# Two half products instead of one: splitting the eight-matmul products of the next block between the picks of this one

## The chip, the cores and the metric

One core of one Trainium2 chip runs the whole program. The metric is the time of one execution in device microseconds (us); lower is better. Engines are named as in the profile: PE multiplies matrices, DVE does vector work, ACT does activation functions and scaled copies, POOL issues the gathers, SP issues the other loads and stores.

## The reference

One encoder layer for 1,280 tokens of 1,024 numbers in float32: a recurrent and convolutional mixer, cross attention over 256 memory tokens, and a retrieval layer that takes 128 rows of two expert tables for each token. The time is in the last one:

```python
def peer(x, g_peer, w_pq, sub_keys, u_tab, v_tab):
    ...
    s = jnp.einsum('thpk,hpnk->thpn', q, sub_keys).astype(jnp.float32)
    sv, si = lax.top_k(s, PEER_TOPK)
    cand = (sv[:, :, 0, :, None] + sv[:, :, 1, None, :]).reshape(T, N_PEER_HEADS, PEER_TOPK * PEER_TOPK)
    ...
    cv, ci = lax.top_k(cand, PEER_TOPK)
    eidx = jnp.take_along_axis(cand_idx, ci, axis=-1)
    gate = jax.nn.softmax(cv, axis=-1)
    ...
    def block(args):
        xb, idx, g = args
        ub = jnp.take(u_tab, idx, axis=0)
        vb = jnp.take(v_tab, idx, axis=0)
        act = jax.nn.gelu(jnp.einsum('td,tkd->tk', xb, ub).astype(jnp.float32)) * g
        return jnp.einsum('tk,tkd->td', act.astype(xb.dtype), vb)
```

Before it stands `x + CrossAttn(RMSNorm(x), RMSNorm(mem))` with four heads, and after it a final RMSNorm.

## The kernel before

The tokens are ten blocks of 128, one token to a partition. The first 860 us or so are the mixer and the preparation of weights; nothing of that is touched. Then comes, block after block, a **walk** over the block's 128 **picks**. Pick k is the k-th expert of each of the 128 tokens: one gather of 128 rows of 2,048 float32 numbers (1.0486 MB), the u row and the v row side by side, into one of eight ring slots (slot k mod 8).

Each pick passes through five engines. POOL issues the gather (L508) once the slot is free. DVE forms the dot product of the u row with the token (L949). ACT applies gelu and the gate (L674, L676) and, for six of eight slots, writes the result on a diagonal (L681). PE multiplies diagonal and v row into the block's sum, two matmuls (L1353), which frees the slot. For slots 1 and 5 DVE adds the v row itself, two picks later (L963), and that frees the slot. So a slot comes free only when PE or DVE has done its pick, and POOL takes the slots strictly in order.

Between the picks of block b the engines do the attention and the choice of experts for block b + 1. Every engine walks the same picks, and a table says before which pick each step stands: `STEADY` (L113, blocks 1 to 8), `SECOND` (while block 0 is walked) and `FIRST` (block 0 itself, with no walk beside most of it). The helper `upto(turn)` does the picks up to that number, then the step follows. The steps and their names in the table:

- `norm`: ACT scales, PE turns the tile, DVE multiplies (L1079, L1081).
- `sc`: PE's two score products of eight matmuls each (L1387), into banks 6 and 7. `soft`: DVE's maxima (L1085) once both are done, ACT's exponentials (L717), DVE's division (L1088, L1090), PE's transposes (L1381), ACT's copy (L721).
- `xo`: two products; `x2`: DVE adds them to the tokens (L1094), ACT and DVE take the norm (L660 to L664, L1096), PE copies the tokens into the sum (L1398).
- `tr`: PE's transposes, DVE's scaling (L1099), PE's second transposes, ACT's copy to `H` (L726).
- `q`: four products, one for each pair of heads. `top`, `cand`, `expert`: DVE's choice for that pair (top16 from L984, cand_top from L1001, experts from L1038); ACT's exponential of the gates stands at `expert` (L734). `top` waits for its product.

A step that waits holds the picks behind it on its own engine. The next block's gathers need the choice to be finished; SP's load of the next tokens and its store of the result follow the same signals.

Of the kernel before, what the change touches and what calls it, by code (L numbers as in the profile page):

```python
# [24 lines left out]
KD = D // P  # L25
# [79 lines left out]
def dve_rank(k):  # L105
# [4 lines left out]
PE_PICKS, DVE_PICKS = GROUPS * len(BY_PE), GROUPS * len(BY_DVE)  # L110


STEADY = dict(norm=18, sc=(22, 27), soft=32, xo=(38, 43), x2=48, tr=53, q=(58, 68, 80, 92),  # L113
              top=(64, 78, 92, 106), cand=(69, 83, 97, 111), expert=(73, 87, 101, 115))


FIRST = dict(norm=18, sc=(24, 30), soft=36, xo=(42, 48), x2=54, tr=60, q=(66, 3, 9, 15),
             top=(72, 9, 18, 27), cand=(75, 12, 21, 30), expert=(78, 15, 24, 33))
# [5 lines left out]
              q=(84, 90, 96, 102), top=(90, 99, 108, 117), cand=(93, 102, 111, 120),  # L124
              expert=(96, 105, 114, 123))
# [18 lines left out]
def build(nc, a):  # L144
# [11 lines left out]
    with ctx:  # L156
# [13 lines left out]
        at = [0]  # L170
# [56 lines left out]
        H0, XC, AC, BC = (piece(D) for _ in range(4))  # L227
# [12 lines left out]
        qk = QK.rearrange("p (k n) -> p k n", k=KD)  # L240
        vo = VO.rearrange("p (k n) -> p k n", k=KD)
        wp = [w.rearrange("p (k n) -> p k n", k=KD) for w in (WPA, WPB)]
# [7 lines left out]
        def bank(b, n=1):  # L250
            return ps[:, b * BANK:(b + n) * BANK]
# [271 lines left out]
        def _(act):  # L523
# [184 lines left out]
            def attend(b, par, upto, at):  # L708

                upto(at["norm"])  # L710
                if type(b) is not int:
                    act.wait_ge(y_store, 16 * b - 16)
                front_norm(b, x1_load, ss1, rs1, xa_norm, 16 * b + 16)
                upto(at["soft"])
                act.wait_ge(mx_ready, b + 1)
                for h in range(NH):
                    ins = act.activation(BC[:, h * NMEM:(h + 1) * NMEM], PF[1][:, h * NMEM:(h + 1) * NMEM],  # L717
                                         ACT.Exp, bias=nmx[:, h:h + 1], accum_out=sme[:, h:h + 1])
                ins.then_inc(p_ready, 1)
                act.wait_ge(pt_done, b + 1)  # L720
                act.activation(AC, PF[0], ACT.Copy).then_inc(pt_ready, 1)  # L721
                upto(at["x2"])
                front_norm(b, x2_ready, ss2, rs2, xp_norm, b + 1)
                upto(at["tr"])
                act.wait_ge(t3_done, b + 1)
                act.activation(H[par], PF[1], ACT.Copy).then_inc(h_ready, 1)  # L726

# [20 lines left out]
            upto = walker(0, 0)  # L748
# [4 lines left out]
            with act.Fori(0, (NB - 2) // 2) as pair:  # L753
                for par in (1, 0):
                    b = pair * 2 + (2 - par)
                    upto = walker(b, par)
# [438 lines left out]
        def _(t):  # L1195
# [111 lines left out]
            w = None  # L1307
# [71 lines left out]
            def transposes(dst, src):  # L1379
                for k in range(KD):  # L1380
                    ins = t.transpose(dst[:, k * P:(k + 1) * P], src[:, k * P:(k + 1) * P], ident[:, :])  # L1381
                return ins

            def product(ends, dst, lhs, w, half):

                for k in range(KD):
                    ins = t.matmul(dst, lhs[:, k * P:(k + 1) * P], w[:, k, half * BANK:(half + 1) * BANK],  # L1387
                                   start=k == 0, stop=k == KD - 1)
                if ends is not None:
                    ins.then_inc(ends, 1)  # L1390
# [19 lines left out]
            def attend(b, par, upto, at):  # L1410

                upto(at["norm"])
                t.wait_ge(xa_norm, b + 1)
                transposes(PF[0], AC).then_inc(t1_done, 1)
                upto(at["sc"][0])
                t.wait_ge(h1_ready, b + 1)
                t.wait_ge(qk_load, 16 if type(b) is int else 32)
                product(None, bank(6), BC, qk, 0)
                upto(at["sc"][1])
                product(sc_done, bank(7), BC, qk, 1)  # L1420
                upto(at["soft"])
                t.wait_ge(pn_ready, b + 1)
                transposes(PF[0], BC).then_inc(pt_done, 1)
                upto(at["xo"][0])
                t.wait_ge(pt_ready, b + 1)
                t.wait_ge(vo_load, 16 if type(b) is int else 32)
                product(None, bank(6), AC, vo, 0)
                upto(at["xo"][1])
                product(xo_done, bank(7), AC, vo, 1)
                upto(at["x2"])  # L1430
                keep_x2(b, par)
                upto(at["tr"])
                t.wait_ge(xp_norm, b + 1)
                transposes(PF[0], AC).then_inc(t2_done, 1)
                t.wait_ge(h2_ready, b + 1)
                transposes(PF[1], BC).then_inc(t3_done, 1)

            def score(b, upto, at, lo, hi):

                for q in range(lo, hi):  # L1440
                    upto(at["q"][q])
                    if type(b) is int and b == 0:
                        t.wait_ge(wpa_load if q < 2 else wpb_load, 16)
                    if q == 2:
                        t.wait_ge(h_ready, b + 1)
                    product(s_done, bank(4 + q), BC, wp[q // 2], q % 2)

            def mixer():

# [98 lines left out]
```

## Time and profile before

| | |
|---|---|
| median of three runs | 4320.66 us (4314.53 to 4324.39) |
| the profiled execution, its time | 4324.86 us |
| the profiled execution, its span | 4322.9 us |
| PE busy | 3435.0 us, 79% |
| DVE busy | 3005.0 us, 70% |
| ACT busy | 1597.7 us, 37% |
| POOL busy | 1575.8 us, 36% |
| gathers | 1280, and 1377.92 MB on the queue that carries them |

The span is from the first instruction to the last; the time is about 2 us longer. Busy shares are means over stages that differ: in the mixer the DMA queues carry 28 to 200 GB/s, in the walks about 400. What a step is worth must be read from the stretch of one block between the rows that wait for DMA.

### The profile page before, as it was taken

The page shows a single profiled execution, that of the slowest core. Times are in us where ns is not written, and L with a number is a line of the kernel's source. Part 1 is how long each engine was busy: PE and PEld are TensorE (multiplying, and loading weights), DVE is VectorE, ACT ScalarE, POOL GpSimd, SP SyncE. Part 2 cuts the span into 40 slices and gives each one's busy share as a digit, 9 for nine tenths or more (in the row PEclk, how much of TensorE's full clock was granted, in tenths as well). Part 3 has the DMA queues.
Part 4 walks back from the last instruction along what each step waited for, and adds up shares of the span by engine and source line. Part 5 has one row for each costly group of instructions (what it writes and reads, how often), then busy time and mean ns, then how long its engine had stood idle before and what let it go on. Part 6 is the DMA issues. An engine that isn't in the chain of part 4 may idle for free.

```text
span 4322.9 us, 37591 instructions
## 1 busy us (share of the span) xinstructions
PE 3435.0 (79%) x7676; PEld 1502.0 (35%) x7676; DVE 3005.0 (70%) x6000; ACT 1597.7 (37%) x4241; POOL 1575.8 (36%) x1485
## 2 busy tenths in 40 slices
PE   8999979878768868778877877876876886887676
PEld 4554434323323323323333333332332332332222
DVE  2347951386686886886796796696697697688665
ACT  4334241034334334334334334434333434433333
POOL 0001231124344344344444444434434444444443
PEclk9999999989889889888988988988988998988988
DMA  2002555299989999999999999999999999999998
GB/s 105 28 29 105 197 180 200 84 362 396 387 347 402 393 405 394 392 402 394 404 387 397 406 391 398 406 393 407 399 396 402 387 388 403 386 389 402 422 422 347
DMA packets 210693, 1462.86 MB, mean 338 GB/s; under 512 B 25616, under 2 KB 25744, under 8 KB 41872
## 3 DMA queue, kind: packets, MB, share of 16 engines
q0 software_dynamic: 194880, 1377.92, 78.9%
q1 hardware_dynamic: 15568, 82.43, 5.2%
q8 instruction: 61, 1.00, 0.1%
q14 instruction: 184, 1.51, 0.1%
HBM read 1424.61 MB, written 35.65 MB: 338 GB/s over the span
## 4 chain that ended last, share of the span: by engine, by line
PE 28%; DVE 27%; DMA 19%; issue 8%; ACT 4%; DVEq 3%; POOL 1%; ACTq 1%; POOLq 0%; PEldq 0%
DMA arena<-in_uv,arena 19%; PE ps L1353 15%; DVE arena L949 7%; PE ps L1387 7%; DVE arena L901 5%; DVE arena L963 3%; PE ps L1339 3%; DVE arena L1030 1%; DVE arena L1027 1%; DVE arena L1032 1%; DVE arena L987 1%; PE ps L1381 1%; DVE arena L994 1%; POOL arena L508 1%; DVE arena L988 1%
## 5 line engine op out<-in xcount | busy, mean ns | idle before, releaser
L1353 PE MATMUL ps<-arena 128*128 128x512 f32 x3840 | 2058.2, 690 | 774.0 <-ACT arena L681 772.4
L508 POOL DMA_INDIRECT arena<-in_uv,arena x1280 | 1445.1, 1129 | 1949.1 <-PE ps L1353 808.4
L949 DVE SCALAR_TENSOR_TENSOR arena<-arena 128x1024 f32<-128x1024 f32 x1280 | 1535.2, 1223 | 616.8 <-DMA arena<-in_uv,arena 606.0
L1353 PEld LDWEIGHTS ps<-arena 128*128 128x128 f32 x3840 | 820.0, 221 | 1981.3 <-ACT arena L681 1087.3
L674 ACT ACTIVATE acts<-dots 128x1 f32<-128x1 f32 x1280 | 258.3, 202 | 1864.8 <-DVE arena L949 1805.5
L1387 PE MATMUL ps<-arena 128*128 128x512 f32 x1280 | 562.1, 592 | 0.0
L681 ACT ACTIVATE arena<-ident,gated 128x128 f32<-128x128 f32 x960 | 385.7, 402 | 68.4 <-issue 2.9
L963 DVE SCALAR_TENSOR_TENSOR arena<-arena,gated 128x1024 f32<-128x1024 f32 x310 | 397.3, 1282 | 5.6 <-ACT gated L676 5.6
L1387 PEld LDWEIGHTS ps<-arena 128*128 128x128 f32 x1280 | 243.3, 190 | 306.4 <-issue 306.4
L1237 PE MATMUL ps<-arena 128*128 128x512 f32 (+1 forms) x768 | 279.7, 524 | 3.5 <-DVE arena L789 2.9
L676 ACT ACTIVATE gated<-arena,acts 128x1 f32<-128x1 f32 (+1 forms) x640 | 188.5, 295 | 65.4 <-issue 3.4
L676 ACT ACTIVATE gated<-GAT,acts 128x1 f32<-128x1 f32 (+1 forms) x640 | 188.5, 295 | 53.5
L901 DVE SCALAR_TENSOR_TENSOR arena<-arena,cols 128x1295 f32<-128x1295 f32 x120 | 200.1, 1668 | 4.2
L1237 PEld LDWEIGHTS ps<-arena 128*128 128x128 f32 x768 | 145.9, 191 | 133.6 <-issue 124.0
L432 POOL TENSOR_TENSOR arena<-arena 128x1295 f32<-128x1295 f32 (+1 forms) x12 | 35.7, 2972 | 395.6 <-ACT arena L595 381.2
L1339 PE MATMUL ps<-arena 128*128 128x512 f32 x320 | 141.9, 602 | 1.9 <-DVE arena L936 1.3
L1262 PE MATMUL ps<-arena 128*128 128x512 f32 x256 | 113.4, 601 | 6.5 <-ACT arena L606 3.3
L674 ACT ACT_TABLE_LOAD x84 | 107.8, 1283 | 1.5
L858 DVE SCALAR_TENSOR_TENSOR arena<-arena 128x1282 f32<-128x1282 f32 x8 | 12.0, 1495 | 137.0 <-ACT arena L585 137.0
L949 DVE DVE_READ_ACCUMULATOR arena<-arena 128x1 f32 x1280 | 105.4, 82 | 0.0
L611 ACT ACTIVATE arena<-ps 128x512 f32<-128x512 f32 x96 | 56.9, 596 | 102.3 <-PE ps L1267 40.4
L936 DVE SCALAR_TENSOR_TENSOR arena<-ps,small,arena 128x512 f32<-128x512 f32 x40 | 29.8, 750 | 91.2 <-PE ps L1339 87.8
(187 smaller groups left out, 2102.1 us busy)
## 6 DMA issues: line engine op xcount, KB each, us to landing
arena<-in_items SPq DMA_DIRECT2D x32, 1024.0 KB, 5.6
arena<-in_uv,arena POOLq DMA_INDIRECT x1280
qk_scratch<-arena POOLq DMA_DIRECT2D x32, 256.0 KB, 2.8
wp_scratch<-arena POOLq DMA_DIRECT2D x32, 256.0 KB, 5.4
vo_scratch<-arena POOLq DMA_DIRECT2D x32, 256.0 KB, 2.5
arena<-qk_scratch SPq DMA_DIRECT2D x2, 4096.0 KB, 14.3
arena<-vo_scratch SPq DMA_DIRECT2D x2, 4096.0 KB, 22.3
arena<-wp_scratch SPq DMA_DIRECT2D x2, 4096.0 KB, 27.7
```

The costliest lines, as they stand in the source:

```text
L508: g.indirect_dma_start(out=ring[r], out_offset=None, in_=a["uv"], in_offset=bass.IndirectOffsetOnAxis(ap=IDXC[:, k:k + 1], axis=0))\
L674: act.activation(acts[:, r:r + 1], dots[:, r:r + 1], ACT.Gelu_apprx_tanh)
L676: ins = act.activation(gated[:, r:r + 1], GAT[par][:, ds(k, 1)], ACT.Copy, scale=acts[:, r:r + 1])
L681: act.activation(diag[r], ident[:, :], ACT.Copy, scale=gated[:, r:r + 1])\
L901: ins = v.scalar_tensor_tensor(xp(c, 0, L31), ci(c, j, L31), w[j], xp(c, 0, L31), ALU.mult, ALU.add)
L949: v.scalar_tensor_tensor(out=ring[r][:, 0:D], in0=ring[r][:, 0:D], scalar=1.0, in1=H[par], op0=ALU.mult, op1=ALU.mult, accum_out=dots[:, r ...
L963: ins = v.scalar_tensor_tensor(ACCV, rows, gated[:, s:s + 1], ACCV, ALU.mult, ALU.add)
L1237: ins = t.matmul(ps[:, base + lo:base + lo + size], w[:, k * P:(k + 1) * P], hT[:, k, lo:lo + size], start=k == 0, stop=k == KD - 1)
L1262: ins = t.matmul(o, w[:, q * D + k * P:q * D + (k + 1) * P], mT[:, k, :], start=k == 0, stop=k == KD - 1)
L1339: ins = t.matmul(bank(2 + half), lhs, wo_mix[:, grp * CH + c, half * BANK:(half + 1) * BANK], start=c == 0, stop=c == CH - 1)
L1353: ins = t.matmul(ACC[par][:, half * BANK:(half + 1) * BANK], diag[r], ring[r][:, D + half * BANK:D + (half + 1) * BANK], start=False, stop ...
L1387: ins = t.matmul(dst, lhs[:, k * P:(k + 1) * P], w[:, k, half * BANK:(half + 1) * BANK], start=k == 0, stop=k == KD - 1)
```

## The change

A product of the next block is issued as four matmuls, three picks of the walk, and the other four, wherever a walk runs beside it (the tables `SECOND` and `STEADY`; with `FIRST` it stays whole). Its finish is told after the second half, as before. The second transposes of `tr` on PE and the copy to `H` on ACT stand three picks behind the first transposes. The steps of `STEADY` are spaced anew: `soft` 32 to 34, `x2` 48 to 51, `tr` 53 to 55, the first `top` 64 to 67 and the last `expert` 115 to 114. No instruction is added or dropped on PE, DVE or ACT apart from loop control.

```diff
-STEADY = dict(norm=18, sc=(22, 27), soft=32, xo=(38, 43), x2=48, tr=53, q=(58, 68, 80, 92),
-              top=(64, 78, 92, 106), cand=(69, 83, 97, 111), expert=(73, 87, 101, 115))
+STEADY = dict(norm=18, sc=(22, 28), soft=34, xo=(39, 45), x2=51, tr=55, q=(61, 73, 85, 97),
+              top=(67, 80, 93, 106), cand=(71, 84, 97, 110), expert=(75, 88, 101, 114))
...
-                upto(at["tr"])
+                upto(at["tr"] + 3)
                 act.wait_ge(t3_done, b + 1)
                 act.activation(H[par], PF[1], ACT.Copy).then_inc(h_ready, 1)
...
-            def product(ends, dst, lhs, w, half):
+            def product(ends, dst, lhs, w, half, upto, rest):
                 for k in range(KD):
+                    if k == KD // 2 and rest is not None:
+                        upto(rest)
                     ins = t.matmul(dst, lhs[:, k * P:(k + 1) * P], w[:, k, half * BANK:(half + 1) * BANK],
                                    start=k == 0, stop=k == KD - 1)
...
-                product(None, bank(6), BC, qk, 0)
+                product(None, bank(6), BC, qk, 0, upto, None if at is FIRST else at["sc"][0] + 3)
...
                 transposes(PF[0], AC).then_inc(t2_done, 1)
+                upto(at["tr"] + 3)
                 t.wait_ge(h2_ready, b + 1)
                 transposes(PF[1], BC).then_inc(t3_done, 1)
...
-                    product(s_done, bank(4 + q), BC, wp[q // 2], q % 2)
+                    product(s_done, bank(4 + q), BC, wp[q // 2], q % 2, upto, None if at is FIRST else at["q"][q] + 3)
```

The other three products of the attention change in the same way as the one shown.

What stands in a row on the engines: first PE in the walk of block 0, which is written out, so that equal rows merge (in the loop of blocks 1 to 8 the same steps stand with register rows between). A row of L1353 with x4 is two picks of PE, and L1387 (L1389 in the changed file) is the product. Before, from the last picks ahead of the score products to the transposes of `soft`:

```order
L1353 MATMUL ps<-arena 128x512 x10
L1387 MATMUL ps<-arena 128x512 x8
L1353 MATMUL ps<-arena 128x512 x8
L1387 MATMUL ps<-arena 128x512 x8
L1353 MATMUL ps<-arena 128x512 x10
L1381 MATMUL ps<-ident,arena 128x128 x8
```

And now:

```order
L1353 MATMUL ps<-arena 128x512 x10
L1389 MATMUL ps<-arena 128x512 x4
L1353 MATMUL ps<-arena 128x512 x4
L1389 MATMUL ps<-arena 128x512 x4
L1353 MATMUL ps<-arena 128x512 x4
L1389 MATMUL ps<-arena 128x512 x4
L1353 MATMUL ps<-arena 128x512 x4
L1389 MATMUL ps<-arena 128x512 x4
L1353 MATMUL ps<-arena 128x512 x6
L1381 MATMUL ps<-ident,arena 128x128 x8
```

Each product has become two runs with two PE picks (of three picks) between, and three PE picks instead of five stand between the last matmul of the scores and the transposes that follow the softmax.

Second DVE in the loop of blocks 1 to 8, at the first `top` (its first instruction is L984; L949 is the dot product of a pick):

```order
 L971 REGISTER_ALU
 L971 COMPARE_AND_BRANCH
+L948 ISA
+L949 SCALAR_TENSOR_TENSOR arena,dots<-arena 128x1024 x3
 L943 ISA
 L984 MAX arena<-ps 128x8 x4
```

Three more dot products, those of picks 64, 65 and 66, stand ahead of the first choice step.

Third DVE in the same loop between `x2` (L1094, L1096) and `tr` (L1099):

```order
 L1094 TENSOR_TENSOR arena<-arena,ps 128x1024
 L1096 RECIPROCAL small<-small 128x1
-L948 ISA
-L949 SCALAR_TENSOR_TENSOR arena,dots<-arena 128x1024 x4
-L943 REGISTER_ALU
-L963 SCALAR_TENSOR_TENSOR arena<-arena,gated 128x1024
-L949 SCALAR_TENSOR_TENSOR arena,dots<-arena 128x1024
+L949 SCALAR_TENSOR_TENSOR arena,dots<-arena 128x1024
+L943 REGISTER_ALU
+L963 SCALAR_TENSOR_TENSOR arena<-arena,gated 128x1024
+L949 SCALAR_TENSOR_TENSOR arena,dots<-arena 128x1024 x3
 L1099 TENSOR_TENSOR arena<-ps,cols 128x1024
```

Four dot products instead of five stand between the two steps.

## Rows read from the trace of the kernel before

**Rows 1.** Windows: us, busy of PE, PEld, DVE, ACT, POOL, granted clock, DMA share, GB/s.

```profile
4032.00:4280.00 248.00, 168.24 (x301) 61.71 (x302) 152.51 (x224) 78.91 (x272) 116.88 (x102) 0.89 1.01 422
2370.00:2380.00 10.00, 6.47 (x18) 3.16 (x17) 7.66 (x12) 5.28 (x14) 3.98 (x4) 0.76 0.95 365
2447.30:2603.60 156.30, 115.28 (x224) 48.16 (x223) 147.89 (x399) 57.73 (x172) 65.53 (x59) 0.87 0.97 391
```

**Rows 2.** DVE in order of time, block 4: dots of picks 25, 30, 35, 63, 121.

```profile
2345.26 1.23 DVE L949 SCALAR_TENSOR_TENSOR arena<-arena 128x1024 f32<-128x1024 f32 x1 [0.21 <-DMA arena<-in_uv,arena]
...
2359.74 1.23 DVE L949 SCALAR_TENSOR_TENSOR arena<-arena 128x1024 f32<-128x1024 f32 x1 [2.92 <-DMA arena<-in_uv,arena]
...
2376.14 1.23 DVE L949 SCALAR_TENSOR_TENSOR arena<-arena 128x1024 f32<-128x1024 f32 x1 [2.14 <-DMA arena<-in_uv,arena]
...
2447.28 1.23 DVE L949 SCALAR_TENSOR_TENSOR arena<-arena 128x1024 f32<-128x1024 f32 x1 [1.25 <-DMA arena<-in_uv,arena]
...
2603.62 1.23 DVE L949 SCALAR_TENSOR_TENSOR arena<-arena 128x1024 f32<-128x1024 f32 x1 [1.09 <-DMA arena<-in_uv,arena]
```

**Rows 3.** POOL in order of time: gathers of picks 30 and 35, block 4.

```profile
2353.74 1.45 POOL L508 DMA_INDIRECT arena<-in_uv,arena  x1 [6.39 <-PE ps L1353]
...
2367.49 0.94 POOL L508 DMA_INDIRECT arena<-in_uv,arena  x1 [5.71 <-PE ps L1353]
```

**Rows 4.** DVE from pick 63 to pick 121 of block 4, grouped: instructions, busy, idle before.

```profile
L949 DVE SCALAR_TENSOR_TENSOR arena<-arena 128x1024 f32<-128x1024 f32 x58 | 68.4, 1220 | 2.0 <-DMA arena<-in_uv,arena 1.8 <-issue 0.2
```

**Rows 5.** DVE at the end of the choice: dot 115 and sum 113.

```profile
2593.16 1.22 DVE L949 SCALAR_TENSOR_TENSOR arena<-arena 128x1024 f32<-128x1024 f32 x1
...
2594.30 1.28 DVE L963 SCALAR_TENSOR_TENSOR arena<-arena,gated 128x1024 f32<-128x1024 f32 x1
```

**Rows 6.** POOL there: the gather of pick 121.

```profile
2596.40 1.14 POOL L508 DMA_INDIRECT arena<-in_uv,arena  x1 [6.10 <-DVE arena L963]
```

**Rows 7.** PE in order of time, block 4, from the first score product.

```profile
2344.18 7.03 PE L1387 MATMUL ps<-arena 128*128 128x512 f32 x16
2351.05 7.03 PE L1353 MATMUL ps<-arena 128*128 128x512 f32 x16
2357.92 7.03 PE L1387 MATMUL ps<-arena 128*128 128x512 f32 x16
...
2371.65 1.04 PE L1381 MATMUL ps<-ident,arena 128*128 128x128 f32 x8
2376.21 10.01 PE L1353 MATMUL ps<-arena 128*128 128x512 f32 x16 [3.53 <-ACT arena L681]
...
2429.17 7.11 PE L1353 MATMUL ps<-arena 128*128 128x512 f32 x12 [2.49 <-ACT arena L681]
2436.12 7.03 PE L1387 MATMUL ps<-arena 128*128 128x512 f32 x16
```

**Rows 8.** DVE at `soft`, `x2` and `tr` of block 4.

```profile
2365.84 1.22 DVE L1085 TENSOR_REDUCE small<-ps 128x4 f32<-128x1024 f32 x1
...
2370.48 1.22 DVE L949 SCALAR_TENSOR_TENSOR arena<-arena 128x1024 f32<-128x1024 f32 x1
...
2408.26 1.21 DVE L1094 TENSOR_TENSOR arena<-arena,ps 128x1024 f32<-128x1024 f32 x1
...
2412.46 1.23 DVE L949 SCALAR_TENSOR_TENSOR arena<-arena 128x1024 f32<-128x1024 f32 x1
...
2419.05 1.22 DVE L949 SCALAR_TENSOR_TENSOR arena<-arena 128x1024 f32<-128x1024 f32 x1 [0.72 <-DMA arena<-in_uv,arena]
...
2424.30 1.23 DVE L1099 TENSOR_TENSOR arena<-ps,cols 128x1024 f32<-128x1024 f32 x1 [4.02 <-PE ps L1381]
```

**Rows 9.** ACT's copy to `H` in block 4.

```profile
2426.71 1.02 ACT L726 ACTIVATE arena<-ps 128x1024 f32<-128x1024 f32 x1 [5.36 <-PE ps L1381]
```

**Rows 10.** PE in the walk of block 0: the first of the four products.

```profile
1126.63 7.03 PE L1387 MATMUL ps<-arena 128*128 128x512 f32 x16
```

**Rows 11.** DVE in the walk of block 0: its first `top`.

```profile
1134.29 0.89 DVE L984 MAX8 arena<-ps 128x8 f32<-128x128 f32 x4
```

More of the change, by code:

```diff
@@ L1417, in attend @@
                 t.wait_ge(qk_load, 16 if type(b) is int else 32)
-                product(None, bank(6), BC, qk, 0)
+                product(None, bank(6), BC, qk, 0, upto, None if at is FIRST else at["sc"][0] + 3)
                 upto(at["sc"][1])
-                product(sc_done, bank(7), BC, qk, 1)
+                product(sc_done, bank(7), BC, qk, 1, upto, None if at is FIRST else at["sc"][1] + 3)
                 upto(at["soft"])
@@ L1426, in attend @@
                 t.wait_ge(vo_load, 16 if type(b) is int else 32)
-                product(None, bank(6), AC, vo, 0)
+                product(None, bank(6), AC, vo, 0, upto, None if at is FIRST else at["xo"][0] + 3)
                 upto(at["xo"][1])
-                product(xo_done, bank(7), AC, vo, 1)
+                product(xo_done, bank(7), AC, vo, 1, upto, None if at is FIRST else at["xo"][1] + 3)
                 upto(at["x2"])
```

## The prediction

> **What bounds the kernel now.** I read the windows first. In the walk of the last block, beside which nothing else runs, the queues move 422 GB/s [rows 1]; a pick is 128 rows of 2,048 numbers of 4 bytes, 1.0486 MB, so DMA alone needs 2.485 us for each. That is the floor of a walk, 318 us for 128 picks. I take block 4 as the sample and ask where its picks fall behind that pace. In the rows of DVE a dot product that waits for DMA marks when a row landed [rows 2]. Between picks 25 and 35 30.88 us pass where ten picks need 24.85: 6.0 us lost. From 35 to 63 71.14 us pass for 69.58: 1.6 lost. From 63 to 121 156.34 us pass for 144.1: 12.2 lost. These two places are what the change can touch, and they have different causes.
>
> At the first one, POOL's gathers of picks 30 and 35 wait 6.39 and 5.71 us for PE [rows 3]. They need the slots of picks 22 and 27, and PE does those only behind the score products, which are 6.87 us each without a break [rows 7]. So whole products cost transfers there.
>
> At the second one DVE is the bound. In the stretch from 63 to 121 it is busy 147.89 of 156.30 us, the drains inside the choice fill most of the rest [rows 1], and of 58 dots nearly none waits: 2.0 us in all [rows 4]. Each of the four choices is a lump on DVE, and the stretch ends when the last one is done: the sum of pick 113, behind dot 115, ends at 2595.58 [rows 5], and the gather of pick 121, which had waited 6.10 us for it, goes out at once [rows 6]. Rows that land early in this stretch are worth nothing.
>
> **The change, part by part.** I go through block 4. From the first score product at 2344.18 on PE does picks at 1.72 us (four in 6.87, the step between the starts of the second and third of [rows 7]), and a half product is 3.43.
>
> Scores. Nothing ahead of pick 22 moves. With halves at 22, 25, 28 and 31, PE does pick 22 by 2344.18 + 3.43 + 1.72 = 2349.3 and pick 27 by 2344.18 + 2 x 3.43 + 5 x 1.72 = 2359.6. The two gathers go out about 3.5 and 7 us earlier, and the 6.0 us are gone at pick 35.
>
> Softmax. The second product is done after four halves and seven PE picks, at 2344.18 + 13.7 + 12.0 = 2369.9. DVE has dot 33 at 2345.26 + 8 x 2.485 + 1.14 = 2366.3, so a new wait of 3.6 us stands at `soft`, where before there is none. Queued behind it on DVE are the dots from 34. They resume 4.64 us after L1085 starts [rows 8], at 2374.5. PE turns the tile and the first pick follows 4.56 us after the start of the transposes and runs slow, four picks in 10.0 instead of 6.9 [rows 7]. Pick 34 is then done near 2383, gather 42 leaves near 2383.8, and the shortest way from a gather to its dot in the trace is 6.0 us (pick 30, [rows 2, 3]): row 42 lands near 2390 where the pace asks for 2387.5. So 2.5 to 3 us of the 6.0 go again.
>
> Values, `x2`, `tr`. PE leaves the four picks at 2389.2; four halves and seven picks more end at 2415. DVE has dot 50 near 2411.5 and waits some 3.5 us at `x2`, new as well. Dots resume 4.20 us after L1094 [rows 8], at 2419.2; four dots later `tr` waits for pick 54 on ACT and PE and for the transposes, which before took 5.25 us from the dot of the last pick (2419.05 to 2424.30, [rows 8]); L1099 then starts near 2429.2. Rows 57 to 61 lose about 2.3 us more by this lateness, against 1.6 before. Of the 7.6 us lost between 25 and 63 the change keeps 5.3: **2.3 us gained** for a block.
>
> Choice. The first `top` stands behind dot 66 instead of 63. The three dots come at DMA's pace, 7.46 us, and only 3 x 1.14 = 3.43 us of DVE work (pitch from [rows 5]) leave the DVE-bound stretch behind it; its end, the sum of 113, comes behind the same work as before, since the last `expert` one pick earlier only changes the order. **4.0 us lost** for a block.
>
> Its product. `top` waits for the second half at 64. Before, the whole product was done 2443.15 - 2424.30 = 18.85 us after L1099 [rows 7, 8], with three PE picks between; now seven stand there, so 18.85 + 4 x 1.72 = 25.7 at least, 2454.9. ACT's copy to `H` now stands ahead of pick 58 and holds its gelu until PE's transposes are done. Before it waited 5.36 us [rows 9], mostly while DVE stood too; now it can hold PE for 0 to 3.3 us. That gives 2454.9 to 2458.2. DVE is ready behind dot 66, 2447.28 - 2.3 + 7.46 + 1.14 = 2453.6. The wait is 1.3 to 4.6 us, and all DVE work of the choice is queued behind it. I take **1.5 us lost**, near the low end, because the 18.85 already holds one slow restart of PE.
>
> The other products: the second is complete before its `top`, since PE has the 6 us of the first `expert` to catch up; the third and fourth have their halves done behind an `expert` well ahead of `top`. ACT's exponentials keep their four picks behind `cand`. POOL's copies of the indices and SP's loads and stores follow signals that move by a pick or two and are needed a walk later; the gathers hide them, and without that cover a 0.5 MB load is half a pick. The matmuls themselves cost the same in two runs. In block 0 the product ended at 1133.66 and its `top` began at 1134.29 [rows 10, 11]; now two more PE picks (3.4) and the copy to `H` (1.02, [rows 9]) stand ahead of it, between 0 and 4 us behind DVE, and I take 2.
>
> Sum: 4.0 - 2.3 + 1.5 = 3.2 us for each of the eight steady blocks, 25.6, and 2 in block 0: **27.6 us more**. The profiled execution took 4324.86 us and would take 4352.5; it is 4.2 above the median of 4320.66, and against that the forecast is **4348 us**.
>
> **The rivals.**
>
> *The transfers are won in full.* If PE stays less late than I work out, the 6.0 us at the scores stay won, and the first product is done before dot 66, so nothing is lost at `top`: 4.0 - 6.0 = -2.0 for a block, 16 less in all, 4305 us. It decides from the point where the second half ends before 2453.6. For it: PE's plain work from 2344.2 to that half is only 94 us of the 109 there are (32 picks at 1.72, ten halves, three transposes and the copy of the tokens). Against it: the waits between are chains through ACT, which the change doesn't shorten.
>
> *PE's clock evens it out.* Behind 3.53 and 2.49 us of idle PE needs 10.0 us for four picks and 7.1 for three instead of 6.9 and 5.2, and the granted clock of the window around the first is 0.76, so part of it is at the lower level of 1.2 GHz [rows 1, 7]. If the spread matmuls keep the clock at 2.4 GHz, 3.1 and 1.8 us come back: the gain at the scores rises to 2.3 to 5.4, the wait at `top` goes, and 4.0 less about 4 leaves nothing: 4321 us. Against it: both idle stretches stand in chains through ACT that the change leaves. The Trainium skill says in "TensorE: Matmul & The Clock Gate" (What's actually happening) that the array's default state is throttled and activity releases the throttle; by that rule alone, more evenly spread matmuls would give 4321 us, and by the rows, where the idle stretches stay, 4348. The slow picks behind the two idle stretches agree with the rule.
>
> *All of it is lost.* Nothing is won at the scores, because the waits of DVE at `soft` and `x2` take the place of PE's, and `top` waits its full 4.6: 8.6 for a block, 69 in all, 4390 us.
>
> That the split is not made is excluded: the order of the instructions shows it on PE in every steady block.
>
> **How the numbers follow.** Forecast 0.60, won in full 0.15, clock 0.20, all lost 0.05. The range runs from the first rival's time, 4305, to the forecast with the top of its wait: 4.0 - 2.3 + 4.6 = 6.3, 50 us, and 4 in block 0, so 4375. Within 0.2% of the median (8.6 us), about what a measurement of this kernel can tell from no change, I put 0.21, faster 0.14, slower 0.65; a little of the forecast's own low end falls within.
>
> **What would show it.** Right: the gathers of picks 30 and 35 wait less than 2 us for PE; L1085 and L1094 stand behind waits of some 3.5 us each; the first `top` is idle before L984 for 1 to 5 us; from there to the resumption of DMA's pace DVE is busy throughout, and 63 to 121 takes some 162 us. Wrong: no idle time before L984, rows 35 to 63 at 2.485 us each, or a choice stretch in which DVE waits for rows, since then its start would not set its end.

## The result and the profile after

The changed kernel takes 4365.85 us, the median of four runs (4360.26 to 4368.98), against 4322.28 for the kernel before on the same chip: a ratio of 1.0103, 95% interval 1.0085 to 1.0120. It is 43.6 us slower where 27.6 were forecast, inside the range. The profiled execution took 4360.26 us with a span of 4358.4.

I read the stretches that the prediction named, in block 4 again. POOL, the gathers of picks 30, 35 and 42 (start, duration, engine, line, idle time before and what ended it):

```profile
2359.35 0.94 POOL L508 DMA_INDIRECT arena<-in_uv,arena  x1 [1.77 <-PE ps L1353]
...
2369.67 1.06 POOL L508 DMA_INDIRECT arena<-in_uv,arena  x1 [0.53 <-issue]
...
2393.10 1.20 POOL L508 DMA_INDIRECT arena<-in_uv,arena  x1 [3.71 <-PE ps L1353]
```

The first two waited 6.39 and 5.71 us in [rows 3]; most of that wait is gone (on the mean of blocks 1 to 8 the first now waits 2.35 us and the second 0.62). The third is late, since PE's pick 34 now stands behind the softmax. DVE at `soft`, `x2` and `tr`, as in [rows 8]:

```profile
2379.18 1.22 DVE L1085 TENSOR_REDUCE small<-ps 128x4 f32<-128x1024 f32 x1 [1.80 <-PE ps L1389]
...
2424.20 1.22 DVE L1094 TENSOR_TENSOR arena<-arena,ps 128x1024 f32<-128x1024 f32 x1 [1.90 <-PE ps L1389]
...
2439.87 1.23 DVE L1099 TENSOR_TENSOR arena<-ps,cols 128x1024 f32<-128x1024 f32 x1 [5.66 <-PE ps L1381]
```

The first two waits are new. Over blocks 1 to 8 L1085 waits 1.76 to 3.31 us and L1094 0.19 to 2.59. Then DVE from the dot of pick 63 to the first `top`:

```profile
2456.00 1.23 DVE L949 SCALAR_TENSOR_TENSOR arena<-arena 128x1024 f32<-128x1024 f32 x1 [1.40 <-DMA arena<-in_uv,arena]
...
2457.15 1.28 DVE L963 SCALAR_TENSOR_TENSOR arena<-arena,gated 128x1024 f32<-128x1024 f32 x1
2459.68 1.23 DVE L949 SCALAR_TENSOR_TENSOR arena<-arena 128x1024 f32<-128x1024 f32 x1 [1.24 <-DMA arena<-in_uv,arena]
...
2462.14 1.23 DVE L949 SCALAR_TENSOR_TENSOR arena<-arena 128x1024 f32<-128x1024 f32 x1 [1.23 <-DMA arena<-in_uv,arena]
...
2464.63 1.23 DVE L949 SCALAR_TENSOR_TENSOR arena<-arena 128x1024 f32<-128x1024 f32 x1 [1.25 <-DMA arena<-in_uv,arena]
...
2468.61 0.89 DVE L984 MAX8 arena<-ps 128x8 f32<-128x128 f32 x4 [2.75 <-PE ps L1389]
```

Three dots wait for rows, 1.24 + 1.23 + 1.25 = 3.72 us, and then `top` waits 2.75 for the second half of its product. In the kernel before the same `top` began right behind the sum after dot 63, without either:

```profile
2448.43 1.28 DVE L963 SCALAR_TENSOR_TENSOR arena<-arena,gated 128x1024 f32<-128x1024 f32 x1
2449.63 0.89 DVE L984 MAX8 arena<-ps 128x8 f32<-128x128 f32 x4
```

In the changed kernel PE shows why the half is late, and ACT's copy to `H` stands in the middle of it:

```profile
2443.36 6.37 PE L1353 MATMUL ps<-arena 128*128 128x512 f32 x8 [3.53 <-ACT arena L681]
2449.56 1.04 PE L1381 MATMUL ps<-ident,arena 128*128 128x128 f32 x8
2452.63 5.42 PE L1353 MATMUL ps<-arena 128*128 128x512 f32 x12 [2.04 <-ACT arena L681]
2457.89 3.60 PE L1389 MATMUL ps<-arena 128*128 128x512 f32 x8
2461.32 3.60 PE L1353 MATMUL ps<-arena 128*128 128x512 f32 x8
2464.75 3.60 PE L1389 MATMUL ps<-arena 128*128 128x512 f32 x8
```

```profile
2450.63 1.02 ACT L726 ACTIVATE arena<-ps 128x1024 f32<-128x1024 f32 x1 [4.31 <-PE ps L1381]
```

PE now stands twice behind L1099: 3.53 us ahead of picks 55 and 56, which then take 6.20 us (two undisturbed picks take 3.43), and 2.04 us for the diagonal of pick 58, which ACT makes only behind this copy. From L1099 to `top` 28.74 us pass, and 28.72 to 28.87 in the eight blocks; the prediction had 25.7 and up to 3.3 for the copy, so it is near the upper end. Last, the stretch of the choice: the window from dot 63 to dot 121 with its columns as in [rows 1], the dots in it grouped as in [rows 4], and its end as in [rows 5, 6]:

```profile
2456.00:2618.80 162.80, 124.19 (x239) 51.53 (x238) 148.01 (x400) 57.34 (x172) 62.95 (x59) 0.86 0.96 378
```

```profile
L949 DVE SCALAR_TENSOR_TENSOR arena<-arena 128x1024 f32<-128x1024 f32 x58 | 68.5, 1221 | 5.1 <-DMA arena<-in_uv,arena 5.1
```

```profile
2608.69 1.22 DVE L949 SCALAR_TENSOR_TENSOR arena<-arena 128x1024 f32<-128x1024 f32 x1
...
2609.84 1.28 DVE L963 SCALAR_TENSOR_TENSOR arena<-arena,gated 128x1024 f32<-128x1024 f32 x1
```

```profile
2611.93 1.14 POOL L508 DMA_INDIRECT arena<-in_uv,arena  x1 [5.01 <-DVE arena L963]
```

DVE does the same work as before, 148.01 us against 147.89, in 162.8 us instead of 156.3. The dots wait 5.1 us in all, 1.40 of it ahead of dot 63 itself and 3.72 ahead of the three behind it; from pick 67 to 120 they don't wait at all.

**The account.** I took the starts of L949, L963 and L984 in blocks 1 to 8 and averaged over the eight. "Lost" is the time between two dots beyond 2.485 us for each pick. All in us for a block:

| kernel | ratio | lost 25 to 39 | lost 39 to 63 | idle at dots ahead of `top` | wait of `top` | idle at dots inside | drains and dot 121 | DVE work | dot 63 to 121 |
|---|---|---|---|---|---|---|---|---|---|
| before | 1 | 4.70 | 2.28 | 0.00 | 0.00 | 1.07 | 7.64 | 147.87 | 156.56 |
| after | 1.0103 | 1.16 | 4.36 | 3.03 | 3.25 | 0.00 | 8.02 | 148.01 | 162.31 |
| e2_space_only | 1.0036 | 4.24 | 3.54 | 2.79 | 0.00 | 0.22 | 8.32 | 147.88 | 159.22 |
| e4_choice_late | 1.0049 | 4.47 | 1.49 | 2.78 | 0.00 | 1.26 | 7.89 | 148.14 | 160.07 |
| e3_q0_early | 1.0048 | 1.78 | 4.23 | 3.49 | 0.00 | 0.03 | 8.45 | 147.95 | 159.92 |
| e1_split_only | 1.0108 | 2.17 | 5.15 | 0.00 | 5.39 | 0.10 | 8.04 | 147.89 | 161.42 |
| e8_choice_split | 1.0006 | 4.79 | 1.43 | 0.00 | 1.00 | 0.13 | 7.56 | 147.94 | 156.63 |
| e11_values_whole | 1.0098 | 1.54 | 5.12 | 2.63 | 2.96 | 0.16 | 8.29 | 148.05 | 162.09 |
| e6_scores_split | 0.9940 | 1.56 | 3.63 | 0.00 | 0.00 | 0.67 | 8.01 | 147.88 | 156.56 |
| e12_scores_and_three | 0.9951 | 1.77 | 3.39 | 0.00 | 0.00 | 0.01 | 8.20 | 147.85 | 156.06 |
| e9_choice_short | 1.0054 | 5.28 | 1.87 | 0.00 | 0.00 | 3.98 | 7.88 | 148.01 | 159.87 |
| e10_choice_shift | 1.0077 | 5.34 | 1.65 | 3.25 | 0.00 | 3.39 | 6.75 | 148.24 | 161.62 |
| e7_choice_long | 1.0004 | 4.42 | 1.79 | 0.00 | 0.00 | 2.45 | 6.61 | 148.16 | 157.23 |
| e5_choice_early | 1.0099 | 4.81 | 4.06 | 0.00 | 1.20 | 8.69 | 7.53 | 143.26 | 159.48 |

(In e5 the first `top` and its wait stand ahead of dot 63.) After against before: 3.54 won to pick 39, 2.08 given back to pick 63, 5.75 lost to pick 121, and 0.54 + 0.24 more in the rest of the walk, 0 to 25 and 121 to 128: 5.07 for a block, 40.5 in eight. Block 0 lost 82.1 us against 80.0, and 6.4 us were won ahead of the walks, which is told at the end. That gives 36.2, and the spans differ by 35.5. The walks alone are 42.6 us longer, which is what stands beside the 43.6 of the medians.

### The profile page after: what moved, and what is told of

Read it like the earlier page. It is cut to its first block, busy times and chain, and to the rows that moved or that the text cites. A ratio compares the mean times of both kernels' runs of the same rounds, so it can differ in the third digit from the quotient of the medians.

```text
span 4358.4 us, 37279 instructions
## 1 busy us (share of the span) xinstructions
PE 3442.6 (79%) x7676; PEld 1503.7 (35%) x7676; DVE 3003.8 (69%) x6000; ACT 1588.1 (36%) x4233; POOL 1568.6 (36%) x1485
## 3 DMA queue, kind: packets, MB, share of 16 engines
q14 instruction: 192, 1.57, 0.1%
## 4 chain that ended last, share of the span: by engine, by line
DVE 32%; PE 30%; DMA 14%; issue 7%; ACT 4%; DVEq 3%; ACTq 1%; POOL 1%; POOLq 0%
PE ps L1353 17%; DMA arena<-in_uv,arena 13%; DVE arena L949 10%; PE ps L1389 8%; DVE arena L901 5%; DVE arena L963 3%; PE ps L1339 3%; DVE arena L1030 1%; DVE arena L1027 1%; DVE arena L1032 1%; DVE arena L987 1%; PE ps L1381 1%; DVE arena L994 1%; DVE arena L988 1%; ACTq L675 1%
## 5 line engine op out<-in xcount | busy, mean ns | idle before, releaser
L1353 PE MATMUL ps<-arena 128*128 128x512 f32 x3840 | 2076.7, 692 | 804.1 <-ACT arena L681 803.8
L949 DVE SCALAR_TENSOR_TENSOR arena<-arena 128x1024 f32<-128x1024 f32 x1280 | 1534.1, 1223 | 592.3 <-DMA arena<-in_uv,arena 588.6
L1353 PEld LDWEIGHTS ps<-arena 128*128 128x128 f32 x3840 | 820.7, 222 | 2007.8 <-ACT arena L681 1119.1
L1389 PE MATMUL ps<-arena 128*128 128x512 f32 x1280 | 580.0, 598 | 0.0
L963 DVE SCALAR_TENSOR_TENSOR arena<-arena,gated 128x1024 f32<-128x1024 f32 x310 | 397.6, 1282 | 2.2 <-ACT gated L676 2.2
L1389 PEld LDWEIGHTS ps<-arena 128*128 128x128 f32 x1280 | 247.6, 194 | 313.2 <-issue 313.2
L1339 PE MATMUL ps<-arena 128*128 128x512 f32 x320 | 140.8, 599 | 1.9 <-DVE arena L936 1.3
L1262 PE MATMUL ps<-arena 128*128 128x512 f32 x256 | 114.6, 607 | 6.2 <-ACT arena L606 3.3
L949 DVE DVE_READ_ACCUMULATOR arena<-arena 128x1 f32 x1280 | 105.9, 83 | 0.0
```

The costliest lines, as they stand in the source:

```text
L949: v.scalar_tensor_tensor(out=ring[r][:, 0:D], in0=ring[r][:, 0:D], scalar=1.0, in1=H[par], op0=ALU.mult, op1=ALU.mult, accum_out=dots[:, r ...
L963: ins = v.scalar_tensor_tensor(ACCV, rows, gated[:, s:s + 1], ACCV, ALU.mult, ALU.add)
L1262: ins = t.matmul(o, w[:, q * D + k * P:q * D + (k + 1) * P], mT[:, k, :], start=k == 0, stop=k == KD - 1)
L1339: ins = t.matmul(bank(2 + half), lhs, wo_mix[:, grp * CH + c, half * BANK:(half + 1) * BANK], start=c == 0, stop=c == CH - 1)
L1353: ins = t.matmul(ACC[par][:, half * BANK:(half + 1) * BANK], diag[r], ring[r][:, D + half * BANK:D + (half + 1) * BANK], start=False, stop ...
```

## The experiments

The theory that I took into the runs, A: the later start of the choice costs about 4.0 us for a block and the wait of its first `top` about 3.2, because DVE is the bound from there to pick 121.

**The places alone.** e2_space_only is the kernel before with the changed kernel's `STEADY`; e4_choice_late takes only the choice's places from it:

```diff
 STEADY = dict(norm=18, sc=(22, 27), soft=32, xo=(38, 43), x2=48, tr=53, q=(58, 68, 80, 92),
-              top=(64, 78, 92, 106), cand=(69, 83, 97, 111), expert=(73, 87, 101, 115))
+              top=(67, 80, 93, 106), cand=(71, 84, 97, 110), expert=(75, 88, 101, 114))
```

> Whole products as before, at the new places of every step. Theory A: no wait before L984, L1085 or L1094, the scores lose their 6 us as before, and the choice starts three picks later: 4.0 us more for a block, 32 in all, 4354. Rival C (the halves are what costs): 4322, as before.

> The kernel before with nothing changed but the places of the choice's steps on DVE and ACT, which are those of the changed kernel (first top behind dot 66, last expert behind dot 113); its products stay whole and where they were. Theory A: three picks fewer share the time of the choice, 4.0 us more for a block, 32 in all, 4354, with no wait before L984. Rival E (the start does not matter, since the last expert comes a pick earlier and ends the stretch): within 5 us of 4322.

Measured: e2 4343.96 us (1.0036, 1.0024 to 1.0049), e4 4345.23 (1.0049, 1.0033 to 1.0065), with no wait before L984 in blocks 1 to 8 of either. Of the changed kernel's 43.6 us some 16 (e2) to 21 (e4), by the ratios, come without any halves, from the choice's places. That is less than the 32 of theory A. e2 in block 4, the dot of pick 66 and `top` behind it:

```profile
2465.38 1.23 DVE L949 SCALAR_TENSOR_TENSOR arena<-arena 128x1024 f32<-128x1024 f32 x1 [1.25 <-DMA arena<-in_uv,arena]
...
2466.53 0.89 DVE L984 MAX8 arena<-ps 128x8 f32<-128x128 f32 x4
```

The three dots at DMA's pace bring 2.79 us of idle, 1.07 - 0.22 of idle inside go, and 0.7 come at the drains and dot 121: the later start is worth some 2.7 for a block, not 4.0.

**The wait alone.** e3_q0_early is the changed kernel with one number changed:

```diff
-STEADY = dict(norm=18, sc=(22, 28), soft=34, xo=(39, 45), x2=51, tr=55, q=(61, 73, 85, 97),
+STEADY = dict(norm=18, sc=(22, 28), soft=34, xo=(39, 45), x2=51, tr=55, q=(58, 73, 85, 97),
```

> The changed kernel with the first choice product three picks earlier on PE (halves at 58 and 61 in place of 61 and 64), its top left behind dot 66. Theory A: three picks of PE less stand ahead of the second half, 3 x 1.72 = 5.2 us, more than the 2.8 to 4.0 us that the first L984 waits, so that wait goes, and with it 3.25 us for each of 8 blocks: 26 less than the changed kernel, 4340. Rival D (the stretch is bound by something else, the last gathers or PE, and the wait lies beside it): 4366, as the changed kernel.

Measured: 4346.74 us (1.0048, 1.0033 to 1.0063), 19 us below the changed kernel. DVE's dot 66 and `top` in block 4, and PE's two halves:

```profile
2461.79 1.23 DVE L949 SCALAR_TENSOR_TENSOR arena<-arena 128x1024 f32<-128x1024 f32 x1 [1.61 <-DMA arena<-in_uv,arena]
...
2462.94 0.89 DVE L984 MAX8 arena<-ps 128x8 f32<-128x128 f32 x4
```

```profile
2447.92 3.60 PE L1389 MATMUL ps<-arena 128*128 128x512 f32 x8
2451.35 5.31 PE L1353 MATMUL ps<-arena 128*128 128x512 f32 x12
2456.50 3.60 PE L1389 MATMUL ps<-arena 128*128 128x512 f32 x8
```

The second half ends at 2460.10, 2.8 us ahead of `top`, and the wait is gone in all eight blocks. So the wait lay on the path: 0.0055 of the time, some 24 us, by the two ratios, and 22 by the walks of the two profiles, of the 26 that eight waits of 3.25 us add up to.

**The halves alone, and which of them.** e1_split_only is the changed kernel with the `STEADY` of before. e8_choice_split has only the choice's products in halves, at the old places.

> All products are issued as two halves with three picks between, but every step stands at its old place (first top behind dot 63). Theory A (two costs: the choice that starts three picks later, 4.0 us for a block, and the wait of the first top for the second half, about 3.2): the 4.0 are gone, but with less room the waits grow. L1085 waited 2.5 us on the mean in the changed kernel, here DVE comes two picks (4.97 us) earlier and PE has one pick (1.72) less to do, so 5 to 6; L1094 some 2.4; the first L984 some 4. The gain at the scores (1.6) is then gone too: 4 to 6 us more for a block, 4355 to 4370. Rival B (halves cost nothing, the places do): the gain at the scores stays and nothing is lost behind it, 1.6 to 2.3 less for a block, 4304 to 4309.

> The kernel before with only the four choice products in halves, three picks between, every step at its old place. Theory A (the first top waited because its product's second half and the late chain ahead of it added up; halves by themselves cost nothing): the product of block 4 ends three PE picks later, 2443.15 + 5.2 = 2448.3, and the top began at 2449.56; a wait of 0 to 1 us, 4324 to 4330. Rival I (a half behind picks always comes late): a wait of 3 us as in the changed kernel, 4344 or more.

Measured: e1 4370.52 us (1.0108, 1.0089 to 1.0128), e8 4320.83 (1.0006, 0.9993 to 1.0018). In e1 two of the three waits are longer than in the changed kernel, L1085's 4.03 us on the mean (5 to 6 expected) and the first `top`'s 5.39 (some 4 expected); L1094's is 1.24 (2.4 expected). The time lies at the top of A's range, though 2.5 us of the gain to pick 39 stay; from 39 to 63 more than that is lost again. Block 4 of e1:

```profile
2384.39 1.22 DVE L1085 TENSOR_REDUCE small<-ps 128x4 f32<-128x1024 f32 x1 [4.63 <-PE ps L1389]
...
2471.78 0.89 DVE L984 MAX8 arena<-ps 128x8 f32<-128x128 f32 x4 [5.31 <-PE ps L1389]
```

The wait of `top` takes what the old start would have saved. But the halves of the choice's products are not what makes it: by themselves (e8) they cost nothing that can be measured, with 1.0 us of wait against 0.94 less idle inside. So the wait needs the late attention ahead of the product as well. What makes the attention late is not taken apart: no run moved the second transposes of `tr` and the copy to `H`, three picks later in e1, e3, e11 and the changed kernel, by themselves.

e11_values_whole is the changed kernel with its two value products whole:

```diff
-                product(None, bank(6), AC, vo, 0, upto, None if at is FIRST else at["xo"][0] + 3)
+                product(None, bank(6), AC, vo, 0, upto, None)
```

(and so the second.)

> The changed kernel with its two value products whole again, the scores' and the choice's still in halves, all places kept. From pick 39 to 63 the rows of the changed kernel lose 4.4 us on the mean, those of the kernel with halves at the scores alone 3.6, those of the kernel before 2.3. Theory K (halves of the value products bring the wait at L1094, 1.6 us on the mean, and a late `tr`, and so part of the wait of the first top): the wait at L1094 goes, the first L984 waits 1 to 2 us instead of 3.25, 2.5 to 4 us less for a block than the changed kernel, 4334 to 4346. Rival L (the value products have no part in it): 4366, as the changed kernel.

Measured: 4359.08 us (1.0098, 1.0081 to 1.0114). L1094 waits no more, as theory K said, but `top` still waits 2.96 and 39 to 63 loses 5.12: theory K fell, and the value products have no part in the result that can be told apart here.

**A version that keeps the gain.** e6_scores_split has only the score products in halves, and the choice where it was:

```diff
-STEADY = dict(norm=18, sc=(22, 27), soft=32, xo=(38, 43), x2=48, tr=53, q=(58, 68, 80, 92),
+STEADY = dict(norm=18, sc=(22, 27), soft=34, xo=(39, 44), x2=49, tr=54, q=(58, 68, 80, 92),
...
-                product(None, bank(6), BC, qk, 0)
+                product(None, bank(6), BC, qk, 0, upto, None if at is FIRST else at["sc"][0] + 3)
...
-                product(sc_done, bank(7), BC, qk, 1)
+                product(sc_done, bank(7), BC, qk, 1, upto, None if at is FIRST else at["sc"][1] + 3)
```

> The kernel before with only the two score products in halves, and the steps behind them one or two picks later (soft 34, values 39 and 44, x2 49, tr 54); value and choice products whole, the choice at its old places. Theory A': from pick 25 to 39 the rows lose 1.1 us on the mean in the changed kernel and 4.8 in the kernel before; that 3.7 stays, L985's product has 6 us of slack in the kernel before and so no wait: 24 to 30 us less, 4294 to 4300. Rival G (what the halves win at the scores is given back behind them: by the wait at L1085 and by whole value products): 25 to 63 loses 7 us as before, 4320 to 4328.

("L985" there stands for L984.) Measured: 4295.58 us, 0.9940 of the kernel before (0.9924 to 0.9956): 24 us faster than before, and faster than both. The gathers of picks 30 and 35, then DVE at `soft`, `x2` and the first `top` in block 4:

```profile
2339.07 0.93 POOL L508 DMA_INDIRECT arena<-in_uv,arena  x1 [2.02 <-PE ps L1353]
...
2352.82 1.94 POOL L508 DMA_INDIRECT arena<-in_uv,arena  x1 [3.02 <-PE ps L1353]
```

```profile
2357.18 1.23 DVE L1085 TENSOR_REDUCE small<-ps 128x4 f32<-128x1024 f32 x1 [0.74 <-PE ps L1389]
...
2396.10 1.22 DVE L1094 TENSOR_TENSOR arena<-arena,ps 128x1024 f32<-128x1024 f32 x1 [0.77 <-PE ps L1389]
...
2437.24 0.89 DVE L984 MAX8 arena<-ps 128x8 f32<-128x128 f32 x4
```

The transfers are won as in the changed kernel (1.56 lost from 25 to 39 instead of 4.70), the waits at `soft` and `x2` are under 1 us on the mean (0.84 and 0.37), and the choice starts on time. But not all of the 3.14 stays, as A' had it: from 39 to 63 1.35 more are lost, so 1.8 for a block are kept up to pick 63. The walks of the eight blocks are 17.4 us shorter in the profiled execution and that of block 0 1.9; A' met the time of 24 us with a larger gain than the rows show. e12_scores_and_three has the second to fourth product of the choice in halves as well:

> The kernel with halves at the scores alone (it took 4295.6), with the second, third and fourth product of the choice in halves as well; the first stays whole. In the choice of that kernel the dots still wait for rows: 6.1 us between picks 59 and 121 on the mean, some 5.4 of them the four ahead of the first top. If whole products of the choice hold rows back, up to 0.7 us less for a block: 4290 to 4296; if halves come late for their top, a wait before L984 at 78, 92 or 106 and more than 4300.

Measured: 4299.40 us (0.9951, 0.9937 to 0.9964), not to be told from e6, and between the two results that were expected; no `top` waits in it.

**Is it the number of picks that share the choice's time?** So theory A put it. Four kernels move only the choice of the kernel before, products whole:

```diff
-              top=(64, 78, 92, 106), cand=(69, 83, 97, 111), expert=(73, 87, 101, 115))
+              top=(61, 76, 90, 105), cand=(66, 81, 95, 110), expert=(70, 85, 100, 115))
...
+              top=(64, 79, 94, 109), cand=(69, 84, 99, 114), expert=(73, 88, 103, 118))
...
+              top=(64, 77, 90, 103), cand=(68, 81, 94, 107), expert=(72, 85, 98, 111))
...
+              top=(67, 81, 95, 109), cand=(72, 86, 100, 114), expert=(76, 90, 104, 118))
```

They are e5 (its products at 55, 67, 79 and 91), e7 (at 58, 69, 82 and 95), e9 and e10, in this order.

> The kernel before, its products whole, with the first choice product at 55 and the choice spread from 61 to 115 in place of 64 to 115. Theory A (the picks that share the time of the choice are what counts): the mirror of the later start, which measured 19.5 to 25.4 us more in the walks of the eight blocks, 2.4 to 3.2 for a block; here 2.4 to 4.0 less, 4292 to 4304, with 63 to 121 near 9 us behind DMA's pace instead of 12.4. The product is done 5.2 us earlier than before, so no wait before L984. Rival F (the start is already as early as the rows allow: DVE waits for its rows between the steps): within 5 us of 4324.

> The kernel before, its products whole, with the choice spread from 64 to 118 in place of 64 to 115. Theory A: three picks more share its time, 2.4 to 4.0 us less for a block, 4292 to 4304. Rival H (the end of the choice sets it: the sum behind the last expert releases the gather of pick 124, and what is won inside is lost between 121 and the next block): within 5 us of 4324.

> The kernel before, its products whole, with the changed kernel's spacing of the choice but its start at the old place: from 64 to 111, 47 picks, where the changed kernel has 67 to 114 and the kernel before 64 to 115, 51 picks. Theory A (the number of picks that share the choice's time counts): as with the later start, 2.4 to 4.0 us more for a block, 4340 to 4352. Rival J (the place of the first top alone counts): within 5 us of 4320.

> The kernel before, its products whole, with every step of the choice three picks later, from 67 to 118: the changed kernel's start, but 51 picks as before. Theory A (the number of picks counts): within 5 us of 4320. Rival J (the start counts): 2.4 to 3.2 us more for a block, 4340 to 4346.

Measured: e5 4358.36 us (1.0099, 1.0075 to 1.0122), e7 4322.55 (1.0004, 0.9991 to 1.0017), e9 4346.68 (1.0054, 1.0040 to 1.0068), e10 4356.39 (1.0077, 1.0064 to 1.0091). Only e9 came out as A said. Three more picks at the front made the kernel slower, three more at the end changed nothing, and the same number moved later cost more than the later start alone. As a rule on the number of picks A falls. The table says what holds in its place: from dot 63 to dot 121 DVE has 148 us of work wherever the choice stands behind dot 63 (in e5 143, since part of it stands ahead), and the stretch is longer by what DVE stands idle in it. e4 and e10 stand idle ahead of `top`, the changed kernel there and at `top`, e5 and e10 at the dots inside, and e9, whose choice ends earlier, at the dots behind it (117 to 119). e7 adds no room, since its last step is still ahead of dot 121. With the last step at 118, e7 and e10 lose 2.2 and 3.2 us less than the kernel before from 121 to 128, and 1.8 and 2.9 more in the first 25 picks; so a walk is not longer by the stretch alone.

For e5 the trace shows where its idle time at the dots comes from. POOL's gathers of picks 75 and 99, the dots of the same picks, and PE ahead of the first of them:

```profile
2487.37 1.66 POOL L508 DMA_INDIRECT arena<-in_uv,arena  x1 [7.65 <-PE ps L1353]
...
2554.82 1.90 POOL L508 DMA_INDIRECT arena<-in_uv,arena  x1 [8.62 <-PE ps L1353]
```

```profile
2493.67 1.23 DVE L949 SCALAR_TENSOR_TENSOR arena<-arena 128x1024 f32<-128x1024 f32 x1 [3.15 <-DMA arena<-in_uv,arena]
...
2561.35 1.23 DVE L949 SCALAR_TENSOR_TENSOR arena<-arena 128x1024 f32<-128x1024 f32 x1 [4.29 <-DMA arena<-in_uv,arena]
```

```profile
2474.01 3.78 PE L1353 MATMUL ps<-arena 128*128 128x512 f32 x4 [7.57 <-ACT arena L681]
2477.58 7.26 PE L1387 MATMUL ps<-arena 128*128 128x512 f32 x16
2484.68 5.74 PE L1353 MATMUL ps<-arena 128*128 128x512 f32 x13
```

PE waits 7.57 us while DVE is in a step of the choice, and what it does next is one pick, 66, and a whole product of 7.1 us; pick 67 stands behind all that, so its slot and the row of pick 75 come late. That the product's place beside the step makes it is argued from these rows; no run moved that product alone.

## Why the prediction was right, and where its sum was off

- **The two places, and that DVE binds the second.** Right. DVE's work from 63 to 121 is the same 148 us in all kernels with the first `top` behind 63, and the changed kernel's dots there never wait behind `top`. Foretold were some 162 us from 63 to 121; the mean is 162.3. That it fits so closely is luck: the later start was taken 1.3 too dear and the wait 1.75 too cheap. Of the other signs, the idle time before L984 came in all eight blocks; gather 30 waits 2.35 us on the mean and not under 2, and L1085 and L1094 wait 2.56 and 1.57 and not 3.5. The 16 us between forecast and result are, for each of the eight blocks, these two errors, a gain that was 0.8 smaller, and 0.8 that was not foretold.
- **The later start: taken 4.0, measured 2.7.** The step that "only 3 x 1.14 = 3.43 us of DVE work (pitch from [rows 5]) leave the DVE-bound stretch" made the loss too large. The sum behind dot 63 (1.28 us) now lies beside the wait for rows too, 7.46 - 3.43 - 1.28 = 2.75, as the 2.79 of e2 shows; and the 1.07 us for which the dots inside still waited before are swallowed, against 0.7 more at the drains and dot 121. (Of the 2.0 us in [rows 4] 1.25 stand ahead of dot 63 itself, [rows 2].)
- **The wait of the first `top`: taken 1.5, measured 3.25.** This is the term that was too small, and e3 shows its worth by taking it away. The range of 1.3 to 4.6 held it; the choice near the low end did not. The reason given for it, that the 18.85 already holds one slow restart, was right as far as it goes: the transposes, the copy to `H` [rows 9] and one slow restart lie in it. But with two picks ahead of the second transposes PE stands and restarts slowly before these picks and stands again behind the copy, and the second half ended 28.5 us behind L1099 in block 4, 2.8 later than the plain sum of 25.7. So the hold of 0 to 3.3 came out near its top. DVE, too, was ready later than worked out, 26.0 us behind L1099 for 24.4, and so the wait is not longer still.
- **The gain ahead of pick 63: taken 2.3, measured 1.5.** The term that was too large is the 6.0 won at the scores. By the starts of the dots, on the mean of the eight blocks, the kernel before has lost 5.50 us from dot 25 to dot 41 and the changed kernel 0.99: 4.5 won. Block 4, from which the 6.0 were read, loses more than the mean, and the prediction took nothing to be lost ahead of row 42. What is given back came in the size foretold: gather 42 left late, at 2393.10 (with a smaller wait at L1085), and from dot 41 to dot 46 2.4 us are lost against 0.1 before, where 2.5 to 3 were worked out; this is the main part of what goes again behind pick 39. From 46 to 63 2.1 are lost against 1.35 before, 0.8 more where 0.7 were worked out. That last agreement is luck: it was to come from L1094's wait, which was less than half of that foretold and went without effect in e11, and its cause stays open. (6.0 us from a gather to its dot is the shortest way in block 4, not in the whole trace; pick 30 of block 5 took 5.65.)
- **The rest.** Block 0: 2.1 for the 2 taken; its `top` waits 4.39 us. 0.8 us for a block stand where nothing was foretold, 0 to 25 and 121 to 128; single blocks differ there with a standard deviation of 1.4 to 2.4 us. 2.7 + 3.25 - 1.5 + 0.8 is 5.2 (5.07 by the account) against the 3.2 of the sum.
- **Rivals.** "Won in full" asked for `top` without a wait and for transfers that stay won; `top` waited in all eight blocks. Taking its wait away does not make the rival true: e3 has none and is 23 us slower than before, since of the transfers only 1.0 us for a block is kept up to pick 63 there. "All is lost" gave nothing at the scores, and 3.5 us were won there. "PE's clock evens it out" fell: the mean granted clock is 0.900 against 0.901, and PE's picks behind the softmax are slow as before. In the 10 us that begin 6.2 us ahead of them the granted clock is 0.75, where the same stretch of the kernel before has 0.76 in [rows 1]:

```profile
2388.49 6.92 PE L1353 MATMUL ps<-arena 128*128 128x512 f32 x9 [3.46 <-ACT arena L681]
```

```profile
2382.28:2392.28 10.00, 5.17 (x14) 2.58 (x14) 9.61 (x16) 6.16 (x17) 2.58 (x3) 0.75 1.01 420
```

The trace has two instructions for each matmul of the code (a half product is x8). Nine of them in 6.92 us are 0.77 each, against 0.43 in the undisturbed halves (eight in 3.43). The Trainium skill says in "TensorE: Matmul & The Clock Gate" (What's actually happening) that the array's default state is throttled and activity releases the throttle. The trace agrees: behind the idle stretch of 3.46 us the instructions take nearly twice the time, and that stretch stayed, as the rows of before had said that it would.

## What to carry to other kernels

Find the stretch in which one engine has more work than the transfers allow it time for, and count its idle time there; here an edit anywhere else was worth what it changed of that idle time, plus the transfers that it won or lost outside the stretch. Splitting a block of work so that others may pass delays its own end, so do it where the reader of its result has slack (the scores here), and leave in place what starts the bound stretch. Count the places of a step anew when it moves: the choice of the kernel before, moved by three picks with its 51 kept (e10), cost 33 us by the ratio, more than the later start alone. That in a ring of eight slots the move changes which slot waits for the step is argued from the rows of e5, and no run shows it for e10.

## What was not expected of the hardware

The part ahead of the walks, in which the order of the work is the same in all fourteen kernels, is not equally long in their profiles: the first dot of block 0 starts at 863.0 us before, at 856.6 after, and from 856.0 to 863.9 in the twelve others, with whole products at both ends (e5 and e10). Between before and after, most of the difference arises from about 600 to 720 us. Windows from there, of before, then of after (us, busy PE, granted clock, DMA share, GB/s):

```profile
570.00:640.00 70.00, 50.78 (x167) 0.87 0.52 187
640.00:700.00 60.00, 56.82 (x167) 0.93 0.70 266
```

```profile
570.00:640.00 70.00, 53.07 (x177) 0.89 0.54 190
640.00:700.00 60.00, 56.76 (x172) 0.97 0.76 290
```

The granted clock is a little higher in the second, and the queues move more; which of them makes the difference, if either, is not shown. So of a difference of spans between two single profiles up to 8 us may come from there; I compared medians, and the walks apart.
